# The front of the mixer: the first modulation step's rows ahead of the turns of the meta tokens and of the C array on TensorE

## The chip, the cores and the metric

The kernel runs on one core of one Trainium2 chip. Everything is float32, in part split into two parts of lower precision for TensorE. The metric is the device time of one execution in microseconds (us). A core has five engines, each with an instruction stream of its own, which it works off in the written order: TensorE (PE, matmuls; PEld is its weight load), VectorE (DVE), ScalarE (ACT), GpSimd (POOL) and SyncE (SP, here only an issuer of DMAs). They wait for each other by semaphores.

## The reference

The program is two transformer blocks one after the other over 256 tokens of width 1024. The change lies in the first microseconds of the first one, ahead of its state-space mixer. What is computed there:

```python
shift1, scale1, gate1, shift2, scale2, gate2 = jnp.split(silu(c) @ ada_w[0] + ada_b[0], 6, axis=-1)
h = rms_norm(x, norm1_g) * (1 + scale1) + shift1
# s5_mixer(h): discretise 64 groups x 64 complex states
dt = exp(log_dt);  ab = exp(lam * dt);  bb = ((ab - 1) / lam) * b      # per group
# scan over tokens: s_t = ab * s_(t-1) + bb @ u_t ;  y_t = Re(c @ s_t) + d_skip * u_t
# then gelu(y) * sigmoid(gelu(y) @ w_glu + b_glu), the gate, the feed-forward block
# second block: 16 meta tokens are put ahead of the 256 tokens (h = concat([meta, x]))
```

`silu(c) @ ada_w[0]` is a vector (1024) times a matrix 1024 x 6144. Its first 4 x 512 columns are shift1 and scale1, and the mixer can't start without them.

## The kernel before, in words

All of it is one program with hand-written order: a block of Python for each engine, and semaphores `S["..."]` between them. The front of the mixer does four things side by side.

**The modulation.** `ada_w` comes in units of 1024 x 256 (1 MB each) through a ring of four slots, `RING`, issued by SP in the order of use (`take`, line 433). The first four units are issued at once; unit u after that waits until `unit_done` says that unit u - 4 has been used. Two units make one step of 512 columns: `ada_rows(s)` on TensorE multiplies them with `CACT` (silu of c, broadcast to 32 columns) into bank 4 of PSUM, eight matmuls for each unit (the trace shows two records for each float32 matmul of this kind), and each half waits for its own unit. ScalarE's `row_copy(s)` (line 681) brings the row to SBUF, `ada_cols(s)` on TensorE turns it into columns in bank 7. DVE adds the bias (`modulation(0, 16)`, line 1201) when four steps are through.

**The norm.** `stat(0)` on TensorE sums the squares of x, ScalarE's `std(0)` (lines 547 to 550) makes the reciprocal root, DVE's `scaled(0)` (line 986) and ScalarE's `shift(0)` (line 572) make h.

**The C array and the meta tokens.** GpSimd issues the DMAs of `s5_b` and `s5_c` (lines 482, 486), SP and ScalarE the others. TensorE turns the 16 meta tokens (eight transposes, line 2061, into bank 6) and C (16 transposes, line 2067, into banks 0 to 3, after the semaphore `cm_loaded`). ScalarE's `c_compact` copies both out (line 691, and line 697 four times).

**The powers of B.** DVE multiplies B by the powers of lambda, k = 0 to 3 (lines 1262 to 1267), into two alternating pairs of buffers; ScalarE's `b_blocks(k)` (line 712, four copies) spreads them to block-diagonal form and so frees the buffers, TensorE's `bt_of(k)` (line 2085, 16 transposes) turns them, ScalarE's `bt_out(k)` copies them out. DVE's product for k = 2 waits for `b_blocks(0)`, the one for k = 3 for `b_blocks(1)`. Behind the powers DVE makes the angle tables (lines 1271 to 1278), then `modulation`, `scaled(0)`, and everything further of the mixer.

ScalarE's order in this stretch is: c_compact, b_blocks(0), row_copy(0), std(0), b_blocks(1), a table load, row_copy(1), bt_out(0), b_blocks(2), and so on. The names `b_u(kt)` (input products, eight of them, four ahead of ada_rows(5) and four behind ada_rows(6)), `turned_in` (line 1324, DVE's product of their result with the cosines and sines), `states` (lines 1337 and 1338) and `y_of(kt)` are the parts of the scan over the tokens that follow. A matmul written through a helper has line 1746 in the profile, whichever step it belongs to.

Of the kernel before, what the change touches and what calls it, by code (L numbers as in the profile page):

```python
# [101 lines left out]
def build(nc, A, out):  # L102
# [4 lines left out]
    with ctx:  # L107
# [3 lines left out]
        def sem(name):  # L111
            return ctx.enter_context(nc.semaphore(name))
# [223 lines left out]
        def width(u):  # L336
            _, a, b = UNITS[u]
            if _ != "ffn":
                return a * b
            d = u - AT[a] - 2 * (FT // 2)  # L340
            return KT * 256 if d < 0 else down_unit(d)
# [5 lines left out]
        def slot(u, kts, cols):  # L347
            return RING[:, u % SLOTS, 0:kts * cols].rearrange("p (k c) -> p k c", c=cols)
# [17 lines left out]
        S = {n: sem(n) for n in names}  # L366
# [29 lines left out]
        def ada_unit(s):  # L396

            if s < ADA_FRONT:
                return 2 * s
            n = 2 * (s - ADA_LAST)  # L400
            return AT["ada_gap"] + n if n < 4 else AT["ada_late"] + n - 4
# [121 lines left out]
        def _(act):  # L523
# [382 lines left out]
            for tt, (_, rows) in enumerate(KEYS[0:2]):  # L906
                nc.scalar.activation(V2[0:rows, tt, :], PS[0:rows, tt, :], ACT.Copy, scale=RC[0:rows, tt:tt + 1]).then_inc(S["v2_copied"], 1)
# [836 lines left out]
        def _(pe):  # L1744
            def mm(o, lhsT, rhs, start, stop):
                return nc.tensor.matmul(o, lhsT, rhs, start=start, stop=stop)  # L1746

            def loaded(u, i=None):

                n = 16 * (u // SLOTS + 1)  # L1750
                pe.wait_ge(w_loaded[u % SLOTS], n if i is None else i * 16 + n)

            def stat(n):

                T = N_TOK[n]
                if n in SUMMED:
                    pe.wait_ge(S["norm_sum"], 3 * SUMMED.index(n) + 3)
                    for m in range(2):
                        ins = mm(PS[:, STAT_BANK[n], 0:T], ones1024, SQ[:, m, 0:T], m == 0, m == 1)
                    ins.then_inc(S["norm_stat"], 1)  # L1760
                    return
                for m in range(KT):
                    pe.wait_ge(S["norm_sq"], KT * n + m + 1)
                    ins = mm(PS[:, STAT_BANK[n], 0:T], ones1024, SQ[:, m, 0:T], m == 0, m == KT - 1)
                ins.then_inc(S["norm_stat"], 1)
# [48 lines left out]
            def ada_rows(s):  # L1814

                if s >= 1 and not ADA_FIRST < s < ADA_FRONT:
                    pe.wait_ge(S["row_copied"], s if s < ADA_FRONT else s - len(ADA_FFN0))
                if ADA_FIRST <= s < ADA_FRONT:
                    u, j, n = ada_unit(s), s - ADA_FIRST, ADA_FRONT - ADA_FIRST
                    loaded(u)  # L1820
                    loaded(u + 1)
                    w = RING[:, u % SLOTS:u % SLOTS + 2, 0:KT * 256].rearrange("p h (k c) -> p k h c", c=256)
                    for k in range(KT):
                        g = slice(32 * (k % 4), 32 * (k % 4) + n)
                        ins = mm(PS[g, 4, :], HOT[:, k, 5 - j:11 - j], w[:, k, :, :], j == 0 and k < 4, j == n - 1 and k >= 4)
                    ins.then_inc(S["unit_done"], 2)
                    return
                for h in range(2):
                    u = ada_unit(s) + h
                    loaded(u)  # L1830
                    w = slot(u, KT, 256)
                    b, c0 = 4 if s < ADA_FRONT else 7, h * 256
                    for k in range(KT):
                        g = slice(32 * (k % 4), 32 * (k % 4) + 32)
                        ins = mm(PS[g, b, c0:c0 + 256], CACT[:, k:k + 1].broadcast_to([P, 32]), w[:, k, :], k < 4, k >= 4)
                    ins.then_inc(S["unit_done"], 1)
# [217 lines left out]
            for i, r in enumerate((6, 7, 9, 11, 15, 5, 16, 13)):  # L2054
                ins = nc.tensor.transpose(PS[:, 6, i * PAIRS:(i + 1) * PAIRS], LROW[0:PAIRS, r, :], ident[0:PAIRS, 0:PAIRS])
            ins.then_inc(S["lam_ready"], 1)
            pe.wait_ge(S["meta_loaded"], 16)
            pe.wait_ge(S["lam_used"], 1)
            meta = SG[0:NMETA, :, :, :].rearrange("p a b c -> p (a b c)")
# [6 lines left out]
                for k in range(KT):  # L2066
                    ins = nc.tensor.transpose(PS[:, 2 * i + k // 4, (k % 4) * P:(k % 4 + 1) * P], CRAW[:, i, k, :], ident)  # L2067
            ins.then_inc(S["ct_ready"], 1)
            pe.wait_ge(S["cexp_ready"], 1)
            ada_rows(0)  # L2070
            stat(0)
            ada_cols(0)
            ada_rows(1)
# [406 lines left out]
```

## Time and profile before

Three runs: 1291.48, 1291.85 (median) and 1293.08 us. The profile is of one execution. Its own total time is not listed apart; its span, from the first to the last instruction, is 1291.0 us, so that at most some 2 us of a run lie around it.

| | before |
|---|---|
| span | 1291.0 us |
| TensorE matmul busy | 1246.7 us (97%) |
| VectorE busy | 857.8 us (66%) |
| ScalarE busy | 604.6 us (47%) |
| GpSimd busy | 50.7 us (4%) |
| chain that ended last, by engine | PE 86%, DVE 6%, DMA 3%, ACT 3%, issue 1% |
| mean granted TensorE clock | 0.984 of full speed |
| read from HBM | 244.66 MB |

The clock 1.00 is TensorE's level of 2.4 GHz, 0.50 the one of 1.2 GHz. The 97% is a mean over the whole program, in which the long feed-forward stages weigh most; in the first 60 us TensorE is busy for 41.9 us only. "Idle before, releaser" in a row is the time for which the engine stood still just ahead of it, and what ended that.

### The profile page before, as it was taken

What the parts mean: (1) busy time and instruction counts of PE and PEld (TensorE: products, weight loads), DVE (VectorE), ACT (ScalarE), POOL (GpSimd) and SP (SyncE); (2) the same over time, 40 slices, a digit from 0 to 9 for tenths busy, and PEclk for the clock granted to TensorE, in tenths of its full rate; (3) what the DMA queues carried; (4) which work ended last, traced back from release to release, by engine and by line L of the source; (5) the groups of instructions that cost most, each with busy time, mean ns of one, the idle gap of its engine ahead of it and who ended that gap; (6) DMA issues with size and microseconds to landing.
All of it is one profiled execution on the core that took longest, in us unless ns stands there. A gap on an engine that the chain in (4) does not pass through costs nothing.

```text
span 1291.0 us, 25331 instructions
## 1 busy us (share of the span) xinstructions
PE 1246.7 (97%) x10936; PEld 1164.8 (90%) x10936; DVE 857.8 (66%) x1173; ACT 604.6 (47%) x781; POOL 50.7 (4%) x67
## 2 busy tenths in 40 slices
PE   5889899999999999999999999999999999999997
PEld 4668799999966489999999999999998999999997
DVE  6999678887537766768556655447459666666443
ACT  5845543433335565543345434336334545544342
POOL 5300000100000000000000000000000000000000
PEclk8979999999999999999999999999999999999998
DMA  9975478987652928655565554455455443655452
GB/s 263 310 229 177 152 250 299 327 294 258 213 180 91 299 80 281 215 176 167 162 206 182 174 184 147 156 187 158 137 164 158 137 131 131 200 191 193 143 179 74
DMA packets 219704, 247.01 MB, mean 191 GB/s; under 512 B 5872, under 2 KB 209088, under 8 KB 219616
## 3 DMA queue, kind: packets, MB, share of 16 engines
q1 hardware_dynamic: 211616, 218.63, 53.0%
q0 software_dynamic: 7648, 26.86, 6.2%
q8 instruction: 68, 1.11, 0.4%
q10 hardware_dynamic: 352, 0.23, 0.1%
q14 instruction: 20, 0.16, 0.0%
HBM read 244.66 MB, written 1.05 MB: 190 GB/s over the span
## 4 chain that ended last, share of the span: by engine, by line
PE 86%; DVE 6%; DMA 3%; ACT 3%; issue 1%; POOL 0%; DVEq 0%; ACTq 0%; POOLq 0%
PE PS L1746 85%; DMA ARENA<-in_s_c_im 1%; ACT PARTS L592 1%; DMA RING<-in_ffn_w_gate 1%; DVE ARENA L1154 1%; DMA RING<-in_w_in 1%; DMA RING<-in_ada_w 0%; DMA RING<-in_mla_w_uq 0%; DVE X L1158 0%; ACT ARENA L712 0%; DVE PARTS L1012 0%; PE PS L2375 0%; DVE ARENA L1324 0%; DVE WL L1034 0%; PE PS L2067 0%
## 5 line engine op out<-in xcount | busy, mean ns | idle before, releaser
L1746 PE MATMUL PS<-PARTS 128*128 128x256 f32 (+3 forms) x3608 | 839.9, 283 | 0.0
L1746 PEld LDWEIGHTS PS<-PARTS 128*128 128x128 f32 (+1 forms) x3608 | 619.4, 189 | 1.4 <-issue 0.9
L1034 DVE TENSOR_TENSOR WL<-RING,PARTS 128x2048 fp32r<-128x2048 f32 (+2 forms) x189 | 387.4, 2053 | 242.5 <-ACT PARTS L592 241.9
L1746 PE MATMUL PS<-HH,WL 128*128 128x256 f32 (+3 forms) x1832 | 520.8, 284 | 3.1 <-ACT SG L789 1.0
L1746 PE MATMUL PS<-HH,PARTS 128*128 128x256 f32 (+3 forms) x1832 | 518.6, 283 | 0.0
L592 ACT CAST PARTS<-RING 128x2048 fp32r<-128x2048 f32 (+2 forms) x189 | 324.2, 1717 | 302.1 <-DMA RING<-in_w_ffn_out 68.0
L1746 PEld LDWEIGHTS PS<-HH,WL 128*128 128x128 f32 (+1 forms) x1832 | 345.1, 188 | 9.1 <-issue 4.9
L1746 PEld LDWEIGHTS PS<-HH,PARTS 128*128 128x128 f32 (+1 forms) x1832 | 344.3, 188 | 0.4
L1746 PE MATMUL PS<-PARTS,WL 128*128 128x256 f32 (+1 forms) x832 | 236.7, 285 | 0.8 <-DVE PARTS L1645 0.5
L1746 PEld LDWEIGHTS PS<-PARTS,WL 128*128 128x128 f32 x832 | 158.1, 190 | 2.6 <-issue 2.0
L1746 PE MATMUL PS<-ARENA 128*32 128x63 f32 (+8 forms) x864 | 59.9, 272 | 4.7 <-issue 3.3
L1746 PEld LDWEIGHTS PS<-ARENA 128*32 128x32 f32 (+4 forms) x864 | 39.5, 128 | 23.5 <-issue 14.2
L1056 DVE SCALAR_TENSOR_TENSOR ARENA<-ARENA,CACT 128x512 f32<-128x512 f32 x63 | 47.3, 751 | 2.1
L1087 DVE TENSOR_TENSOR SQ<-PS,RSTD 128x512 f32<-128x512 f32 (+1 forms) x33 | 23.1, 698 | 33.8 <-PE PS L1746 33.8
L614 ACT ACTIVATE SG<-SG 128x544 f32<-128x544 f32 (+1 forms) x22 | 14.2, 645 | 59.0 <-DVE SG L1081 59.0
L618 ACT CAST PARTS<-SG 128x512 fp32r<-128x512 f32 (+3 forms) x44 | 27.5, 626 | 24.3 <-DVE SG L1072 11.2
L1746 PEld LDWEIGHTS PS<-H,ARENA 32*128 32x128 f32 (+1 forms) x576 | 31.2, 251 | 7.3 <-issue 4.7
L1746 PE MATMUL PS<-H,ARENA 32*128 32x64 f32 (+4 forms) x576 | 33.5, 344 | 3.7 <-DVE ARENA L1324 3.7
L1098 DVE TENSOR_TENSOR PARTS<-SG,PARTS 128x512 fp32r<-128x512 f32 (+3 forms) x44 | 30.5, 693 | 0.0
L1746 PE MATMUL PS<-SQ,CN 128*128 128x256 f32 (+2 forms) x106 | 25.7, 388 | 4.7 <-DVE SQ L1024 2.3
L612 ACT ACTIVATE SG<-SG,SMALL 128x256 f32<-128x256 f32 x22 | 10.0, 502 | 42.7 <-DVE SG L1081 42.7
L1746 PEld LDWEIGHTS PS<-SQ,CN 128*128 128x128 f32 (+1 forms) x106 | 19.0, 188 | 9.2 <-DVE SQ L1024 2.7
(348 smaller groups left out, 992.7 us busy)
## 6 DMA issues: line engine op xcount, KB each, us to landing
RING<-in_w_ffn_in SPq DMA_DIRECT2D x44, 1024.0 KB, 5.1
RING<-in_ada_w SPq DMA_DIRECT2D x32, 1024.0 KB, 8.9
RING<-in_ffn_w_gate SPq DMA_DIRECT2D x22, 1024.0 KB, 5.5
RING<-in_ffn_w_up SPq DMA_DIRECT2D x22, 1024.0 KB, 5.4
RING<-in_w_in SPq DMA_DIRECT2D x20, 1024.0 KB, 5.3
ARENA<-in_ada_w POOLq DMA_DIRECT2D x16, 1024.0 KB, 7.3
RING<-in_ffn_w_down SPq DMA_DIRECT2D x16, 768.0 KB, 4.7
RING<-in_w_ffn_out SPq DMA_DIRECT2D x16, 768.0 KB, 4.2
```

Of the source, the lines that this page charges most:

```text
L592: nc.scalar.copy(WH[:, u % SLOTS, 0:w], RING[:, u % SLOTS, 0:w]).then_inc(S["w_hi"], 1)
L612: ins = nc.scalar.activation(SG[:, p, t, 0:T], SG[:, p, t, 0:T], ACT.Silu, bias=GB[:, p, t:t + 1])
L614: ins = nc.scalar.activation(SG[:, p, :, 0:T], SG[:, p, :, 0:T], ACT.Silu)
L618: nc.scalar.copy(HIDHP[:, j, :, 0:T], SG[:, p, :, 0:T]).then_inc(S["hid_hi"], 1)
L1034: V.tensor_tensor(WL[:, u % SLOTS, 0:w], RING[:, u % SLOTS, 0:w], WH[:, u % SLOTS, 0:w].bitcast(fp32), SUB)\
L1056: ins = V.scalar_tensor_tensor(acc, ADW[:, n % 3, k % 4, :], CACT[:, k:k + 1], acc, MUL, ADD)
L1087: V.tensor_tensor(up, PS[:, 4 * p + 2:4 * p + 4, 0:T], by_token, MUL).then_inc(S["up_read"], 1)
L1098: V.tensor_tensor(HIDLP[:, j, :, 0:T], SG[:, p, :, 0:T], HIDHP[:, j, :, 0:T].bitcast(fp32), SUB)\
L1154: V.scalar_tensor_tensor(y[:, m, :], y[:, m, :], GH[:, k, m:m + 1], RSTD[:, 0:T], MUL, MUL)\
L1746: return nc.tensor.matmul(o, lhsT, rhs, start=start, stop=stop)
```

## The change

TensorE's step `ada_rows(0)` with its wait for `cexp_ready` stood behind the turns of the meta tokens and of C. It now stands ahead of both. Nothing is added or left out on any engine.

```diff
             ins.then_inc(S["lam_ready"], 1)
+            pe.wait_ge(S["cexp_ready"], 1)
+            ada_rows(0)
             pe.wait_ge(S["meta_loaded"], 16)
             pe.wait_ge(S["lam_used"], 1)
             meta = SG[0:NMETA, :, :, :].rearrange("p a b c -> p (a b c)")
...
                 for k in range(KT):
                     ins = nc.tensor.transpose(PS[:, 2 * i + k // 4, (k % 4) * P:(k % 4 + 1) * P], CRAW[:, i, k, :], ident)
             ins.then_inc(S["ct_ready"], 1)
-            pe.wait_ge(S["cexp_ready"], 1)
-            ada_rows(0)
             stat(0)
             ada_cols(0)
             ada_rows(1)
```

TensorE's order at this place, as the difference between the two programs. The names are: SQ in the first row the rows of x as loaded, H the rows of lambda, SG the meta tokens, ARENA (128x128) the C array, RING with CACT the 16 matmuls of `ada_rows(0)`, SQ in the last rows the squares of the norm.

```order
 L2050 MATMUL PS<-CN,SQ 128x128 x16
 L2055 MATMUL PS<-CN,H 128x32 x8
-L2061 MATMUL PS<-CN,SG 128x16 x8
-L2067 MATMUL PS<-CN,ARENA 128x128 x16
 L1746 MATMUL PS<-RING,CACT 32x256 x16
+L2063 MATMUL PS<-CN,SG 128x16 x8
+L2069 MATMUL PS<-CN,ARENA 128x128 x16
 L1746 MATMUL PS<-SQ,CN 128x256 x8
 L1746 MATMUL PS<-CN,ARENA 128x1 x4
```

The 24 transposes of the meta tokens and of C moved behind the 16 matmuls of `ada_rows(0)`, and so behind what these wait for.

The same place of TensorE in the changed program, with the waits of each instruction (`w_loaded0` and `w_loaded1` are the landings of the first and of the second unit, `cm_loaded` that of C):

```order
L1746 MATMUL PS<-RING,CACT 32x256 [waits w_loaded0,cexp_ready]
L1746 MATMUL PS<-RING,CACT 32x256 x7
L1746 MATMUL PS<-RING,CACT 32x256 [waits w_loaded1]
L1746 MATMUL PS<-RING,CACT 32x256 x7
L2063 MATMUL PS<-CN,SG 128x16 [waits lam_used,meta_loaded]
L2063 MATMUL PS<-CN,SG 128x16 x7
L2069 MATMUL PS<-CN,ARENA 128x128 [waits res_ready,cm_loaded]
L2069 MATMUL PS<-CN,ARENA 128x128 x15
L1746 MATMUL PS<-SQ,CN 128x256 [waits norm_sq] x8
```

The waits moved with their instructions; the first transpose of the meta tokens now stands behind the wait for the second unit.

ScalarE's order is the same in both programs. This is what stands on it at the copies of the meta tokens (X) and of C (SG); ARENA<-ARENA,CN four times is one b_blocks, ARENA<-PS 128x512 a row_copy:

```order
L691 COPY X<-PS 128x8x16 [waits meta_ready]
L697 ACTIVATE SG<-PS 64x512 [waits ct_ready]
L697 ACTIVATE SG<-PS 64x512 x3
L712 ACTIVATE ARENA<-ARENA,CN 128x32x16 [waits b_pow]
L712 ACTIVATE ARENA<-ARENA,CN 128x32x16
L712 ACTIVATE ARENA<-ARENA,CN 128x32x16 [waits b_pow]
L712 ACTIVATE ARENA<-ARENA,CN 128x32x16
L681 COPY ARENA<-PS 128x512 [waits unit_done]
L547 ACT_TABLE_LOAD
L549 ACTIVATE STD<-PS,CN 128x256 [waits norm_stat]
L550 ACTIVATE RSTD<-STD 128x256 [waits act_step]
L712 ACTIVATE ARENA<-ARENA,CN 128x32x16 [waits b_pow]
```

Nothing moved here: what stands behind the waits for the two turns stood behind them before. The orders of VectorE, GpSimd and SP are the same as well.

## Rows read from the trace of the kernel before

**Rows 1.** The page: its first line.

```profile
span 1291.0 us, 25331 instructions
```

**Rows 2.** Chain of waits, first 150 us: start us, us, what.

```profile
7.47 12.24 DMA ARENA<-in_s_c_im
...
19.76 3.69 PE PS L2067 x16
...
23.47 0.59 ACT SG L697
...
31.30 2.46 ACT ARENA L712 x4
...
33.79 1.24 DVE ARENA L1265
...
50.28 0.43 DVE VEC L1282
...
69.15 27.00 PE PS L1746 x507
```

**Rows 3.** Timeline, TensorE, 0 to 60 us: start, duration, line, operation, idle before.

```profile
17.87 1.00 PE L2061 MATMUL PS<-CN,SG 16*128 16x16 f32 x8 [0.93 <-DVE ARENA L1224]
19.76 3.68 PE L2067 MATMUL PS<-CN,ARENA 128*128 128x128 f32 x16 [0.89 <-DMA ARENA<-in_s_c_im]
23.36 2.56 PE L1746 MATMUL PS<-RING,CACT 128*32 128x256 f32 x32
25.86 3.72 PE L1746 MATMUL PS<-SQ,CN 128*128 128x256 f32 x16
...
30.29 1.07 PE L1746 MATMUL PS<-RING,CACT 128*32 128x256 f32 x16
...
34.28 1.97 PE L2085 MATMUL PS<-CN,ARENA 128*128 128x128 f32 x16
...
45.31 1.93 PE L1746 MATMUL PS<-RING,CACT 128*32 128x256 f32 x16 [1.27 <-DMA RING<-in_ada_w]
...
49.65 0.95 PE L1746 MATMUL PS<-CN,ARENA 128*128 128x1 f32 x8
```

**Rows 4.** DMA issues, SP: KB each, us from issue to landing; window 1.6 to 1.7.

```profile
RING<-in_ada_w SPq DMA_DIRECT2D x1, 1024.0 KB, 18.7
```

**Rows 5.** The same view, window 2.3 to 2.4: the second unit.

```profile
RING<-in_ada_w SPq DMA_DIRECT2D x1, 1024.0 KB, 22.2
```

**Rows 6.** Timeline, SP: the issues of units 0, 1, and 4 with 5.

```profile
1.67 0.46 SPq L433 DMA_DIRECT2D RING<-in_ada_w  x1
...
2.17 0.59 SPq L433 DMA_DIRECT2D RING<-in_ada_w  x1
...
25.13 3.80 SPq L433 DMA_DIRECT2D RING<-in_ada_w  x2
```

**Rows 7.** Timeline, TensorE's weight loads (PEld), 24 to 26 us.

```profile
24.65 0.80 PEld L1746 LDWEIGHTS PS<-RING,CACT 128*32 128x32 f32 x16 [0.23 <-DMA RING<-in_ada_w]
```

**Rows 8.** Windows: busy us (instructions) of each engine, granted clock, DMA share, GB/s.

```profile
22.00:24.00 2.00, 2.00 (x15) 1.43 (x17) 1.97 (x4) 0.53 (x1) 0.00 (x0) 0.50 1.11 382
24.00:26.00 2.00, 2.00 (x33) 0.85 (x22) 1.97 (x4) 1.94 (x5) 0.00 (x0) 0.83 1.02 365
...
48.00:50.00 2.00, 2.00 (x18) 2.00 (x17) 1.97 (x2) 1.03 (x2) 0.00 (x0) 0.85 1.09 347
...
68.00:70.00 2.00, 0.85 (x17) 0.99 (x20) 2.00 (x4) 0.00 (x0) 0.00 (x0) 0.77 1.10 350
```

**Rows 9.** Timeline, TensorE, 54 to 120 us: b_u and the last y_of.

```profile
54.16 7.72 PE L1746 MATMUL PS<-H,ARENA 32*128 32x64 f32 x256
...
69.15 13.93 PE L1746 MATMUL PS<-H,ARENA 32*128 32x64 f32 x256 [3.72 <-DVE ARENA L1324]
...
117.82 1.48 PE L1746 MATMUL PS<-H,ARENA 128*128 128x256 f32 x8
```

**Rows 10.** Timeline, VectorE, end of the last states(7).

```profile
115.16 0.42 DVE L1338 TENSOR_TENSOR ARENA<-ARENA 128x256 f32<-128x256 f32 x1
```

## The prediction, on record before the changed kernel was run

> **What bounds the kernel now.** I read the chain of waits first, since the share of busy time is a mean over long matmul stages that the change doesn't touch; then the timelines of TensorE, ScalarE and VectorE over the first 60 us; then the landings of the first units; then the granted clock by windows.
>
> In the front no single engine is the bound; the chain goes from one to the next [rows 2]. It stands on the landing of the C array, 7.47 + 12.24 = 19.7 us. Then TensorE turns C (19.76, 3.69 us), ScalarE copies C out from 23.47, and works without a pause through b_blocks(0), row_copy(0), std(0) and b_blocks(1), whose start is at 31.30 and whose end 31.30 + 2.46 = 33.76. VectorE's product for k = 3 has waited for this end and starts at 33.79. From there VectorE is the chain: the rest of the product, 14 us of angle tables, and at 50.28 the copy of the bias rows. Between 33.79 and 50.28 are 16.5 us without a pause. Behind it follow the modulation, h, and from 69.15 the products and the scan on TensorE. So a microsecond that the end of the C turns is later is, by the order of ScalarE, a microsecond at 33.79 and one at 50.28.
>
> The modulation is beside this chain, but close. The step that moves ran at 23.36 for 2.56 us [rows 3]. Its units were issued at 1.67 and 2.17 [rows 6] and landed 18.7 and 22.2 us after their issue [rows 4, 5]: at 20.4 and at 24.4. TensorE's weight load shows the second of them as a wait of 0.23 us that ends at 24.65 [rows 7]. Thus the step stood just where its weights came, and what it waited for cost nearly nothing. The four steps that VectorE needs end with ada_cols(3) at 49.65 + 0.95 = 50.60 [rows 3], ahead of the end of VectorE's copy at 50.28 + 0.43 = 50.71 [rows 2] by 0.1 us only: the two chains are level there.
>
> **The change, part by part.** TensorE reaches the place at 17.87 - 0.93 = 16.94 us [rows 3]. Three things happen there.
>
> *The first half of ada_rows(0)* waits for the first unit until 20.4. Its price at the low clock is that of 45.31, 1.93 us for 16 records, mostly at 0.50 [rows 3, 8]; so it ends at 22.4. Its wait covers the places where the meta turns (17.87) and the start of the C turns (19.76) stood.
>
> *The second half* waits for the second unit until 24.65 [rows 7]. The meta tokens, there since 17.87, and C, there since 19.7, stand behind this wait. The half costs 1.07 us at the full clock (30.29) and 1.93 us at the low one (45.31) [rows 3].
>
> *Then the 24 transposes.* The meta turns took 1.00 us at the low clock, about 0.5 us at the full one (half; an estimate). The C turns took 3.68 us at the low clock [rows 3, 8]; 16 transposes of the same shape took 1.97 us at the full one (34.28) [rows 3]. They ended at 19.76 + 3.68 = 23.44.
>
> So the end of the C turns is bounded: 24.65 + 1.07 + 0.5 + 1.97 = 28.2 if all of it has the full clock, and 24.65 + 1.93 + 1.00 + 3.68 = 31.3 if none has. That is later than 23.44 by 4.8 or by 7.8 us. Which? TensorE was at 0.50 from 22 to 24 us, and a mean of 0.83 over 24 to 26 means that the clock rose at 24.7 [rows 8]; it had been busy since 19.76, for 4.9 us. Later it was busy from 45.31 and the clock rose at 48.6 (mean 0.85 over 48 to 50), after 3.3 us [rows 3, 8]. In the changed order TensorE stands idle from 16.9 to 20.4 and from 22.4 to 24.65, and is busy from then on: with the two delays seen the rise would come between 27.9 and 29.5, both within the C turns, which start at 24.65 + 1.93 + 1.00 = 27.6. With the early rise 1 or 2 of 16 transposes are slow and they end at 29.7, with the late one 8 are, and they end at 30.5. I take 30.1, that is 6.65 us later.
>
> The Trainium skill (TensorE: Matmul & The Clock Gate, What's actually happening) says that the throttled clock is the default and that activity releases it. The trace agrees where TensorE comes out of a pause (0.50 at 22 to 24 us). By that rule the half step and the meta turns can't have the full clock, so that it would put the sum between 6 and 7.8 us and not at 4.8.
>
> What is queued behind: on TensorE stat(0), 3.72 us, which ScalarE's std(0) needs. b_blocks(1) stands right behind std(0) and starts 31.30 - 23.44 = 7.9 us after the C turns' end [rows 2]; std's own two instructions take about 1 us of that, so ScalarE asks for stat(0) some 7 us after the C turns. It is hidden with its 3.72 us [rows 3]; were all of it at half the clock, 7.4 us, it would cost 0.5 us more. On ScalarE everything of [rows 2] from 23.47 to 33.76 moves as a block, 10.3 us, because it has no pause in it. VectorE waits at k = 2 and at k = 3 and starts the second half of k = 3 at 33.79 + 6.65 = 40.4 us. Its 16.5 us to the copy of the bias rows follow, which is then at 56.9 and not at 50.28.
>
> *What is earlier:* unit_done of the first half comes at 22.4, so SP issues unit 4 at 22.4 and not at 25.13 [rows 6]. That is worth nothing: the DMA share is 1.0 to 1.1 in the windows from 22 us on [rows 8], so the queue has work already, and ada_rows(1) has to wait for row_copy(0), which goes with ScalarE's block. Step by step, with landings no closer than 3.0 us (1 MB at 350 GB/s [rows 8]) and ScalarE's order, I get ada_cols(3) at some 53.5, 3 us later than before and 3.5 us ahead of VectorE. So the modulation is off the path, and one side of the tie at 50.7 goes.
>
> *After 57 us* VectorE's order is unchanged, and b_u(4) on TensorE waits for it as before (a pause of 3.72 us ahead of 69.15 [rows 9], which becomes longer). I find no pause on the path afterwards that ends by something that isn't itself moved: the loads of the feed-forward weights are issued as TensorE frees the slots, and GpSimd's as y is ready. So the whole delay is carried to the end.
>
> The sum: span 1291.0 [rows 1] + 6.65 = 1297.7. The span is 0.85 us under the median of the three runs, 1291.85, which becomes **1298.5 us**, slower by 0.5%. Its own range is 1297.7 to 1299.3.
>
> **The rivals.**
>
> *A. The ring is refilled earlier and the front becomes faster.* TensorE is idle in part from 16.9 to 19.76 and the step of 2.1 to 3.9 us could lie there, unit 4 be issued 2.7 us earlier, and the tie at 50.7 be released on one side. It decides by one number: the landing of the second unit, which must be at 18 us or before, so that the C turns still start at 19.76. Then nothing is late, and the gain is at most those 2.7 us, less what VectorE's side of the tie keeps, as it holds 50.7 by itself: 1289.2 to 1291.9, say 1291. Against it is the landing at 24.4 [rows 5, 6]; a run in which it is 6 us earlier isn't shown.
>
> *B. The delay is smaller: full clock or an earlier landing.* All at the full clock gives 4.8 us, 1296.6; each us by which the second unit lands before 24.4 takes off one more.
>
> *C. The clock falls ahead of the first input products.* 256 records of b_u cost 7.72 us at 54.16 with the clock at full and 13.93 us at 69.15 at 0.50, to which it fell at about 69.1 (mean 0.77 over 68 to 70) after the pause of 3.72 us [rows 8, 9]. In the changed kernel TensorE has done ada_rows(4) some 1.5 us before h comes, a new pause. If the clock falls in it, the first four products last 6.2 us longer; the pause ahead of 69.15 absorbs 3.7 us and more of that for TensorE, but VectorE's products need the first four's end, which I put at 72.6 against 70.7: 2 us more, 1300.5.
>
> *D. The clock doesn't fall ahead of the second four.* TensorE then has 6.2 us in hand from 76 us on. The scan on VectorE gives back most: its last states end at 115.16 + 0.42 = 115.6 and the last y starts at 117.82 [rows 9, 10], so 2.2 us can be gained: 1298.5 - 2.2 = 1296.3. Against it: the pause is longer now, 5.5 against 3.72 us, and the clock fell in the shorter one.
>
> *E. The delay is absorbed later on*, by a load or a stage whose start isn't tied to the front. The chain shows none; it would give 1292 to 1293.
>
> **How the numbers follow.** Forecast 0.60 (1298.5), B 0.12 (1296.6), C 0.11 (1300.5), D 0.09 (1296.3), A 0.04 (1291), E 0.04 (1292.5). The range 1295.0 to 1300.9 holds the forecast, B, D and most of C, and leaves out A, E, an end of C with the low clock everywhere, and a B with a much earlier landing, together less than 2 in 10. What a measurement of this kernel can tell from no change is about 0.2%, 2.6 us, so slower means above 1294.4: forecast, B, C and D, less a little for B's tail, 0.91; within 0.2%: E and most of A, 0.06; faster 0.03.
>
> **What would show it.** In the changed profile: the first half of ada_rows(0) at 20.4, the second at 24.65, the meta turns at about 26.6 to 26.8, the C turns with an end at 29.7 to 30.5, ScalarE's pause ahead of line 697's copies 6 to 7 us longer, VectorE's k = 3 product ahead of the tables at about 40.4 with a wait of some 1.5 us before it and one of some 5 us at k = 2, ada_cols(3) some us before VectorE asks for it, and the same distance from VectorE's bias copy to the end as before. I am wrong if C is turned before the second unit lands, if the copy of the bias rows comes before 54 us, or if its delay isn't found again at 120 us, at the start of the first split matmuls.

## The result

| | before | changed |
|---|---|---|
| median of five runs | 1291.85 us (1291.05 to 1296.95) | 1303.9 us (1300.04 to 1307.67) |
| ratio of the runs | | 1.0077, 95% interval 1.0056 to 1.0099 |
| span of the profiled execution | 1291.0 us | 1301.5 us |
| mean granted clock | 0.984 | 0.982 |

The change makes the kernel slower by about 10 us (1.0077 of 1293, 7 to 13 us by the interval); the forecast was 6.65 us, 1298.5, and its range ended at 1300.9. The sign and the place were right, the size was not. Three executions far from all others, two of the kernel before (2434.69 and 2434.90 us) and one with its pause filled (1738.51 us), are left out of the ratios below.

The page of the changed kernel, first lines and chain:

```profile
span 1301.5 us, 25331 instructions
...
PE 1255.3 (96%) x10936; PEld 1170.2 (90%) x10936; DVE 857.9 (66%) x1173; ACT 603.7 (46%) x781; POOL 48.7 (4%) x67
```

The same instructions, and TensorE is busy 8.6 us longer with them: its pace is lower somewhere, beside whatever it waits for. The chain of waits of the first 150 us (start, duration, what), to be laid beside [rows 2]:

```profile
2.17 22.16 DMA RING<-in_ada_w
...
24.38 1.94 PE PS L1746 x16
26.31 0.96 PE PS L2063 x8
27.27 3.62 PE PS L2069 x16
...
30.92 0.59 ACT SG L697
...
38.74 2.46 ACT ARENA L712 x4
...
41.23 1.24 DVE ARENA L1265
...
57.76 0.43 DVE VEC L1282
...
59.79 23.00 PE PS L1746 x416
82.78 2.90 issue
85.69 21.06 PE PS L1746 x379
```

The chain no longer stands on the landing of C but on that of the second weight unit, which is where it was before (24.3). Each piece from the C turns to VectorE's copy of the bias rows has the duration it had in [rows 2] and is 7.4 to 7.5 us later (30.92 for 23.47, 41.23 for 33.79, 57.76 for 50.28). But behind it are things that weren't there: b_u is on the chain from its very start at 59.79, and it is interrupted for 2.90 us at 82.78.

TensorE's timeline of the changed kernel beside [rows 3] (start, duration, operation, idle before):

```profile
21.67 1.93 PE L1746 MATMUL PS<-RING,CACT 128*32 128x256 f32 x16 [4.49 <-DMA RING<-in_ada_w]
24.38 1.94 PE L1746 MATMUL PS<-RING,CACT 128*32 128x256 f32 x16 [0.77 <-DMA RING<-in_ada_w]
26.24 1.03 PE L2063 MATMUL PS<-CN,SG 16*128 16x16 f32 x8
27.20 3.67 PE L2069 MATMUL PS<-CN,ARENA 128*128 128x128 f32 x16
30.67 4.65 PE L1746 MATMUL PS<-SQ,CN 128*128 128x256 f32 x16
```

And beside [rows 9]:

```profile
59.79 13.73 PE L1746 MATMUL PS<-H,ARENA 32*128 32x64 f32 x256 [2.32 <-ACT H L572]
73.44 5.42 PE L1746 MATMUL PS<-RING 128*6 128x512 f32 x32
78.80 3.99 PE L1746 MATMUL PS<-H,ARENA 32*128 32x64 f32 x128
85.69 7.11 PE L1746 MATMUL PS<-H,ARENA 32*128 32x64 f32 x128 [2.90 <-issue]
92.73 6.01 PE L1746 MATMUL PS<-RING 128*6 128x512 f32 x32
```

The first four b_u took 7.72 us before and take 13.73 now, after a pause of 2.32 us that wasn't there. The second four take 3.99 + 2.90 + 7.11 = 14.0, as before in total (13.93), but made up in another way: half of them at the high pace, then a stall, then the low pace.

Milestones of the profiled executions, in us. "copy" is the start of VectorE's copy of the bias rows, "b_u end" the end of the eight input products, "split" the first split matmul of the glu:

| kernel | C turns end | copy | b_u end | split | copy to split |
|---|---|---|---|---|---|
| before | 23.44 | 50.28 | 83.08 | 120.25 | 70.0 |
| changed | 30.87 | 57.76 | 92.80 | 130.85 | 73.1 |
| changed minus before | 7.4 | 7.5 | 9.7 | 10.6 | 3.1 |

So 7.5 of the 10.5 us of span come from the front, and 3.1 from the stage between the copy and the first split matmul, where the two programs are the same. Behind the split matmul both take the same 1170.7 us.

### The profile page after: what moved, and what is told of

It is laid out like the page before. It is cut to its first block, busy times and chain, and to the rows that moved or that the text cites. A ratio compares the mean times of both kernels' runs of the same rounds, so it can differ in the third digit from the quotient of the medians.

```text
span 1301.5 us, 25331 instructions
## 1 busy us (share of the span) xinstructions
PE 1255.3 (96%) x10936; PEld 1170.2 (90%) x10936; DVE 857.9 (66%) x1173; ACT 603.7 (46%) x781; POOL 48.7 (4%) x67
## 3 DMA queue, kind: packets, MB, share of 16 engines
HBM read 244.66 MB, written 1.05 MB: 189 GB/s over the span
## 4 chain that ended last, share of the span: by engine, by line
PE 87%; DVE 4%; DMA 4%; ACT 3%; issue 1%; SPq 0%; DVEq 0%; ACTq 0%
PE PS L1746 86%; DMA RING<-in_ada_w 2%; ACT PARTS L592 1%; DMA RING<-in_ffn_w_gate 1%; DVE ARENA L1154 1%; DMA RING<-in_mla_w_uq 0%; DVE X L1158 0%; DMA RING<-in_w_in 0%; ACT ARENA L712 0%; DVE PARTS L1012 0%; PE PS L2375 0%; DVE WL L1034 0%; PE PS L2069 0%; DVE SQ L995 0%; DVE PARTS L1003 0%
## 5 line engine op out<-in xcount | busy, mean ns | idle before, releaser
L1746 PEld LDWEIGHTS PS<-H,ARENA 32*128 32x128 f32 (+1 forms) x576 | 34.8, 281 | 9.2 <-issue 4.1
L1746 PE MATMUL PS<-H,ARENA 32*128 32x64 f32 (+4 forms) x576 | 37.4, 369 | 5.2 <-issue 2.9
```

## The experiments

The theory after the result had two parts. W: the in-order wait for the second unit holds the C turns back, and ScalarE's unbroken block and VectorE carry that on. K: some 3 us more come from TensorE's pace behind it, out of the pause ahead of b_u. The main rival S: the new place of the step, with the changed refills of the ring, costs by itself. All ratios below are against the kernel before on the same chip, with 95% intervals; 0.1% is 1.3 us.

### Only the wait moves

```diff
+            pe.wait_ge(S["cexp_ready"], 1)
+            loaded(0)
+            loaded(1)
             pe.wait_ge(S["meta_loaded"], 16)
```

Against the kernel before; ada_rows(0) stays where it was.

> The order of before, but TensorE waits for both first units ahead of the turns of the meta tokens; ada_rows(0) itself stays behind the C turns. Theory W (the wait for the second unit holds C back, and ScalarE and VectorE carry that on): the meta turns start at 24.4, the C turns end at 24.4 + 1.0 + 3.7 = 29.1 instead of 23.4, VectorE's copy of the bias rows is at 56 instead of 50.3, and the time is 1297.5 with the first products at the full clock, up to 1300.5 with the low one. Rival S (what costs is the step's work in that place and the changed order of the ring's refills, not the wait): the time of before, 1292, to 1293.

Measured: 1302.19 us, ratio 1.0065 (1.0036 to 1.0093). TensorE:

```profile
24.69 1.00 PE L2064 MATMUL PS<-CN,SG 16*128 16x16 f32 x8 [7.50 <-issue]
25.62 3.67 PE L2070 MATMUL PS<-CN,ARENA 128*128 128x128 f32 x16
```

The 7.50 us ahead of the meta turns are where the added waits stand; the profile names no releaser for them. The meta turns start at 24.69 and the C turns end at 29.29, copy at 56.14, as W says. Rival S falls: with not one instruction of the step moved, most of the loss is there. In time it is 8.4 us (4.7 to 12.0) for 5.9 us in the front.

### Only the first half of the step goes ahead

```diff
+            pe.wait_ge(S["cexp_ready"], 1)
+            ada_rows(0, (0,))
             pe.wait_ge(S["meta_loaded"], 16)
...
             ins.then_inc(S["ct_ready"], 1)
+            ada_rows(0, (1,))
```

Against the kernel before.

> Only the first half of ada_rows(0) (first unit) goes ahead of the turns, the second half stays behind the C turns. Theory W: the first unit lands at 20.4 to 21.6, its half takes 1.93, the C turns end at 27 to 28.2 (+3.6 to +4.8), VectorE's copy comes at 54 to 55, and the time is 1295.5 to 1299.5, by whether the clock is low in the first products. Rival S: half the step gives half of the 12 us, 1298, and SP's issue of unit 4 at 23.6 instead of 25.1 takes 1 us off.

Measured: 1298.92 us, ratio 1.0053 (1.0035 to 1.0071). TensorE:

```profile
21.27 1.94 PE L1746 MATMUL PS<-RING,CACT 128*32 128x256 f32 x16 [4.08 <-DMA RING<-in_ada_w]
24.10 3.67 PE L2069 MATMUL PS<-CN,ARENA 128*128 128x128 f32 x16
```

The C turns end at 27.77, copy at 54.67, 4.4 us later. The time fits both theories; the place of the delay is W's. Unit 0 comes before unit 1, and the delay is the shorter wait.

### Filling the pause ahead of the first input products

```diff
             ada_rows(4)
+            pe.wait_ge(S["norm_std"], 1)
+            keep_warm(5, 5)
             for kt in range(4):
```

Against the changed kernel.

> The changed kernel, with five extra matmuls of 128x256 into a free bank behind ada_rows(4), in the pause of 2.3 us ahead of the first input products. Theory K (some 2 to 3 us of the loss are the low clock in the first four products, 13.7 instead of 7.7 us, which comes from that pause): the four products take 7.7 us, b_u(4) starts 2 to 3 us earlier, the time is 1301. If the low clock there costs nothing, because VectorE sets the start of the second four: 1304, as the changed kernel.

Measured: 1302.58 us, ratio 1.0081 (1.006 to 1.0103), for 1.0077 of the changed kernel: no gain that the intervals show. The clock did stay up at first, but:

```profile
57.40 2.43 PE L1746 MATMUL PS<-CN 128*128 128x256 f32 x10
59.79 4.68 PE L1746 MATMUL PS<-H,ARENA 32*128 32x64 f32 x152
66.27 5.82 PE L1746 MATMUL PS<-H,ARENA 32*128 32x64 f32 x104 [1.80 <-issue]
72.02 5.48 PE L1746 MATMUL PS<-RING 128*6 128x512 f32 x32
77.43 3.74 PE L1746 MATMUL PS<-H,ARENA 32*128 32x64 f32 x118
84.21 7.94 PE L1746 MATMUL PS<-H,ARENA 32*128 32x64 f32 x138 [3.04 <-issue]
```

152 records ran at the high pace (31 ns each), then there is a stall of 1.80 us that waits for nothing the profile shows, and the rest ran at the low pace. The whole of the first four took 12.3 us and not 7.7, and b_u(4) starts 19.7 us after the copy, for 21.0 in the changed kernel. So the clock ahead of the first four is worth 1.4 us there, and the split matmul at 130.60 has 0.25 of them left. K as I had put it (the clock alone) falls: there is a second thing that holds TensorE.

### Raising the clock ahead of the turns

```diff
             ins.then_inc(S["lam_ready"], 1)
+            keep_warm(8, 5)
             pe.wait_ge(S["cexp_ready"], 1)
             ada_rows(0)
```

Against the changed kernel.

> The changed kernel, with eight extra matmuls of 128x256 ahead of ada_rows(0), while TensorE waits for the first unit. Theory: the 7.4 us that the C turns end later are 4.8 us of waiting and 2.6 us of low clock in what follows the wait; with the clock raised ahead the second half of the step, the meta turns and the C turns take 1.07 + 0.5 + 1.97 us, the C turns end at 28.2, and the time is 1301 to 1301.5. Rival: the clock falls again in the wait for the second unit, the C turns end at 30.9 as in the changed kernel, 1304.

Measured: 1304.92 us, ratio 1.0079 (1.0058 to 1.0099). In the front it did what the theory says:

```profile
24.40 1.07 PE L1746 MATMUL PS<-RING,CACT 128*32 128x256 f32 x16 [0.98 <-DMA RING<-in_ada_w]
25.40 0.67 PE L2064 MATMUL PS<-CN,SG 16*128 16x16 f32 x8
26.00 1.97 PE L2070 MATMUL PS<-CN,ARENA 128*128 128x128 f32 x16
```

The C turns end at 27.97 and the copy is at 54.80. So the 7.4 us of the changed kernel are 4.5 of waiting and 2.9 of low clock. But the median shows nothing of these 3 us. In its profiled execution they are lost again in two later places: between copy and split it takes 74.4 us, and TensorE waits 2.9 us for VectorE ahead of a turn of the modulation in the first feed-forward block, a wait that the trace of before doesn't have. The two intervals are each 0.2% wide to either side, so that they don't exclude a gain of 3 us (0.23%) either; what became of it stays open.

### ScalarE alone is held up

```diff
                 act.wait_ge(S["ct_ready"], 1)
+                for _ in range(15):
+                    link(nc.scalar.activation(STD[:, 0:336], CN[:, 0:336], ACT.Copy))
```

Against the kernel before: TensorE's order is untouched and C is turned at 23.39. Later the same with 4 and with 30 activations.

> The order of before on every engine; ScalarE alone is held up by 15 extra activations ahead of its copies of C, some 7 us. Theory W2 (any delay of ScalarE's block at 23.5 us costs more than itself: 7 us in the front, and 2 to 3 us after it, because TensorE, whose modulation steps aren't late, then has a pause ahead of the first input products, falls to the low clock there and fetches instructions where it had a pause before): VectorE's copy of the bias rows at 57 to 58, the end of the second four products 9 to 10 us later than before, the time 9 to 11 us longer than before. Rival R (the extra 3 us come from the new order of the rows and of the ring's refills on TensorE): copy at 57 to 58, but only 7 us longer in the end.

> The order of before, with 4 extra activations on ScalarE ahead of its copies of C, some 2.1 us (15 of them made VectorE's copy of the bias rows 7.7 us later). Theory W2 (a delay of d costs d plus a fixed 2 to 3 us, once TensorE has a pause ahead of the first input products and fetches instructions beside full queues): 4 to 5 us over before, 0.3 to 0.4%. Rival P (the loss is in proportion to the delay, about 1.3 us for each): 2.7 us, 0.2%.

> The same with 30 extra activations, some 15.4 us. Theory W2: 17.5 to 18.5 us over before, 1.35 to 1.42%. Rival P: 20 us, 1.55%.

| extra activations | copy | later by | ratio | in us |
|---|---|---|---|---|
| 4 | 52.36 | 2.1 | 1.0029 (1.0010 to 1.0048) | 3.8 |
| 15 | 57.97 | 7.7 | 1.0074 (1.0048 to 1.0100) | 9.6 |
| 30 | 66.49 | 16.2 | 1.0134 (1.0109 to 1.0160) | 17.3 |

The last column is the ratio times the median of before. With 15 activations the copy is where the changed kernel has it, and so is the time; the split matmul is at 131.03, for 130.85 in the changed kernel. So a loss of this size comes without the new order, and rival R falls by the trace; its 7 us (1.0054) alone would be within the interval.

But it doesn't come by the way that W2 gives. The end of the second four is at 91.08, 8.0 us later than before and not 9 to 10, and b_u(4) starts 19.1 us after the copy (18.9 before); the extra time lies behind the eight products. With 30 activations the stage from copy to split takes 70.3 us, as before, so that a late start doesn't always bring it.

Over the three doses the time grows by 13.5 us for 14.1 us of delay, about one for one, with 1 to 2 us on top that don't grow. That is nearer to W2 than to rival P, but the intervals hold both: P's 20 us (1.55%) at 30 activations is within 1.0109 to 1.0160, and the 1 to 2 us on top are within the interval of each single ratio.

### Filling the pause of the kernel before

```diff
             ada_rows(5)
             ada_rows(6)
+            pe.wait_ge(S["norm_std"], 1)
+            keep_warm(7, 5)
             for kt in range(4, KT):
```

Against the kernel before.

> The kernel before with seven extra matmuls of 128x256 into a free bank behind ada_rows(6), in the pause of 3.7 us ahead of the second four input products. Theory K: the clock stays at full, these products take 7.7 instead of 13.9 us, TensorE reaches the taps 6 us earlier, the scan on VectorE gives back all but 2 us: 2 us faster than before. Rival F (TensorE fetches instructions in that pause; the extra matmuls take the cover away, and a stall of 2.4 to 3.3 us as in the changed kernel stands in the products, and the clock falls with it): no change, or up to 1 us slower.

Measured: 1296.33 us, ratio 1.0017 (1.0003 to 1.0031), 2.2 us more. The stall of rival F is there in the profiled execution (which took 1303.88 us, 7.5 more than the median):

```profile
70.11 4.66 PE L1746 MATMUL PS<-H,ARENA 32*128 32x64 f32 x114 [1.88 <-DVE ARENA L1324]
76.79 7.95 PE L1746 MATMUL PS<-H,ARENA 32*128 32x64 f32 x142 [2.02 <-issue]
```

The high pace lasts for 114 records, then comes a stall of 2.02 us, then the low pace: 14.6 us for the 256, against 13.93 with the low clock throughout [rows 9]. So a high clock at the start of the second four, which I had priced at 6.2 us, gains nothing here: the stall takes the gain of the first half of them, and the clock that falls in the stall that of the second.

### The first two units made small

```diff
+        for _u in range(2):
+            UNITS[_u] = (UNITS[_u][0][:, 0:1, :], 1, 256)
...
-                        ... CACT[:, k:k + 1].broadcast_to([P, 32]), w[:, k, :], k < 4, k >= 4)
+                        ... CACT[:, k:k + 1].broadcast_to([P, 32]), w[:, 0 if s == 0 else k, :], k < 4, k >= 4)
```

The same edit in the order of before (control) and in the changed order. Both leave out seven of the eight row blocks of the first modulation step, so their result is not that of the reference; they serve for their times alone.

> The order of before; of the first two units only the first of eight row blocks is loaded and used eight times (the modulation's first 512 columns are left out in part), so both land before 17 us, and 1.75 MB less traffic stands in the queues. C lands earlier, at 15 to 18, the C turns end at 22 to 23.4, and the time is 0 to 1.5 us under before; it is the control of the next kernel.

> The changed order with the same small first two units. Rival A of the prediction (with the weights there in time the change costs nothing and the earlier refill of the ring gains up to 2.7 us): the time of the small control or up to 2.7 us under it. Theory W: the wait is gone, but the step's own 3.9 us at the low clock (two halves of 1.93) still stand ahead of the C turns, so that these end 2 to 3 us later than in the control, and the time is 2 to 4 us over it.

Measured: control 1296.3 us, ratio 1.0018 (1.0003 to 1.0034); changed order 1296.17 us, ratio 1.0023 (1.0002 to 1.0043). With the weights there in time the order makes no difference that these runs show; the two intervals leave room for some 3 us either way. The two lines of TensorE:

```profile
17.11 3.64 PE L1748 MATMUL PS<-RING,CACT 128*32 128x256 f32 x32
20.69 0.84 PE L2065 MATMUL PS<-CN,SG 16*128 16x16 f32 x8
21.45 1.97 PE L2071 MATMUL PS<-CN,ARENA 128*128 128x128 f32 x16
```

The step stands ahead for 3.64 us, but the clock has risen by its end, and the C turns take 1.97 us and not 3.67: they end at 23.42, in the control at 23.91. My expectation of 2 to 4 us was wrong by this, and rival A's gain of up to 2.7 us from the earlier refill doesn't show. The control has its copy at 50.82, and its first products have the pause of 2.33 us and the low pace (13.93 us) of the changed kernel; copy to split is 72.7 us. So this slower form of the stage comes also without any delay of the front, when TensorE's modulation steps are early.

### The ring's loads held back during the second four

```diff
+                if u == 14:
+                    sp.wait_ge(S["bu_ready"], 5)
                 view, kts, cols = UNITS[u]
```

In SP's loop over the units, once in the changed kernel, once in the kernel before together with the filled pause.

> The changed kernel; SP holds the ring's units 14 to 17 back until the fifth of the input products is done, so that no load of weights stands in the queues while TensorE runs the second four. Theory F (the stall of 2.9 us at 82.8 is TensorE's instruction fetch behind those loads, and the low clock behind it follows from it): no stall there, the second four end near 87 instead of 92.8, the units land by 94, ada_rows(8) waits for them a little, the taps start 2 to 3 us earlier, 1300 to 1301. Rival: the stall is still there, and holding back costs what the loads are later, 1304 to 1306.

> The kernel before with both: the seven extra matmuls in the pause ahead of the second four products, and the same hold of units 14 to 17. Theory F and K together: no stall and the full clock, the second four last 7.7 us instead of 13.9, the taps start 2 to 4 us earlier, and 1 to 2 us are left in the end, as the scan on VectorE takes the rest: 1 to 2 us under before. Rival: as with the extra matmuls alone, 0.1 to 0.2% over before.

Measured: 1305.33 us, ratio 1.0086 (1.0063 to 1.0108), and 1300.79 us, ratio 1.0056 (1.0034 to 1.0079). Both slower than the kernel before, and both traces show what I was after. TensorE of the first:

```profile
77.72 7.86 PE L1748 MATMUL PS<-H,ARENA 32*128 32x64 f32 x255 [0.48 <-DVE ARENA L1326]
88.60 0.47 PE L1748 MATMUL PS<-H,ARENA 32*128 32x64 f32 x1 [3.01 <-issue]
95.31 3.58 PE L1748 MATMUL PS<-RING 128*6 128x512 f32 x16 [2.21 <-DMA RING<-in_ada_w]
```

And of the second, with the same stall beside the loads:

```profile
69.19 7.64 PE L1748 MATMUL PS<-H,ARENA 32*128 32x64 f32 x241 [1.16 <-DVE ARENA L1326]
79.98 0.72 PE L1748 MATMUL PS<-H,ARENA 32*128 32x64 f32 x15 [3.14 <-issue]
```

In the first, SP issued the loads from 79.89 on. The stall at record 128 of the changed kernel is gone, 255 records run at the high pace, and the stall of 3.01 us comes at record 256, now beside the loads. So the stall goes with loads in the queues. The second four took 11.3 us for 14.0; with b_u(4) 1.1 us earlier in this execution, b_u ends 3.7 us earlier (89.07 for 92.80). The rows of steps 7 and 8 gave this back as waits for their late units. No kernel here is faster than the kernel before.

## Why the prediction missed

**Right, by its steps.** The second unit's landing decides (24.38 for the forecast 24.65). ScalarE's block is carried on as one piece of 10.3 us (30.92 to 41.20). VectorE waits 6.07 us at k = 2 and 1.48 at k = 3 (forecast 5 and 1.5). The earlier refill of the ring shows no gain (the small units). The modulation leaves the path: ada_cols(3) ends at 52.65 + 1.05 = 53.70 (forecast 53.5), 4 us ahead of VectorE. The first half of the step starts at 21.67 and not at 20.4, which the wait for the second unit hides.

**The first term that was too small: the end of the C turns.** I took 30.1, between bounds of 28.2 and 31.3; it is 30.87, near the upper one. I had let the clock rise after 3.3 to 4.9 us of work. It rose later, within stat(0), which takes 4.65 us and not 3.72 as in [rows 3]; the whole of the C turns had the low pace, 3.67 us for 1.97. That is 0.8 us of the miss. With the clock raised ahead, the same pieces took 1.07, 0.67 and 1.97 us, so that the size of the clock's part is shown.

**The step that failed: "So the whole delay is carried to the end", with nothing added to it.** From the copy to the first split matmul the kernel before takes 70.0 us, the changed kernel 73.1. I had seen the mechanism as rival C with a chance of 0.11 and 2 us: the pause ahead of b_u (2.32 us) and the clock falling in it. It came. VectorE waited 1.83 us for TensorE at `turned_in`, and b_u(4) starts 21.0 us after the copy instead of 18.9. So C's price was right and its chance far too low. The rows of steps 7 and 8 at a longer low clock add 0.9 (6.01 us; 5.14 before).

**What I hadn't seen at all: the instructions.** I had read that nothing on the path afterwards pauses by itself. The chain of before has two pauses that I passed over:

```profile
96.15 1.29 issue
...
111.83 1.98 issue
```

The changed kernel has a larger one, 2.90 us in the second four. A packet of the instruction queue arrives within it, and only there between 82 and 85.6 us (the view of the queues, window 83 to 83.5: packets, MB, share of 16 engines):

```profile
q8 instruction: 1, 0.02, 14.1%
```

By the trace's records this packet runs from 83.13 to 84.26 us, and TensorE goes on at 85.69. The same holds for each of the 15 such stalls within b_u in all traces here: one packet ends within the stall, and the stall (1.6 to 3.3 us) is over 1.3 to 1.6 us later. When the packet comes depends on the loads. After the start of b_u(4) it took 4.2 us in the kernel before (73.31) and 4.3 in the changed one (83.13), both beside loads, and 1.1 us where the loads were held back (78.85 for 77.72). From the start of b_u(4) to the end of the stall it is 3.99 + 2.90 = 6.9 us in the changed kernel, and 6.4 to 7.2 us in the other executions with this stall and the loads not held back; 128 records without it take 3.9 us. At the low clock they take 13.93 / 2 = 7.0 us by themselves, and no stall is seen: the packet has come by then. That is why rival D's condition, a high clock at the start of the second four, came in the changed kernel (granted clock 1.00 from 78 to 82 us) and gained nothing: the total is 14.0 us for 13.9 before. So the stall adds next to nothing to the loss of the changed kernel; it takes away what a high clock could gain.

Loads in the queues don't bring a stall each time. The first four of the kernel before ran through at the high pace, 7.72 us for 256 records. Their packet came at 55.54, in a stretch in which the queues were less than full; the loads were back from 56 us on (windows of before, the last two columns are DMA share and GB/s):

```profile
54.00:56.00 2.00, 2.00 (x68) 1.84 (x67) 2.00 (x3) 2.00 (x6) 2.00 (x2) 1.00 0.65 203
56.00:58.00 2.00, 2.00 (x80) 2.00 (x76) 2.00 (x3) 2.00 (x5) 2.00 (x1) 1.00 1.03 335
```

The Trainium skill (Runtime: NRT & Kernel Launch, Instruction fetch mechanics) says that the sequencer fetches the next block of 256 instructions by a DMA queue of its own and that crossing to it is mostly hidden. 256 instructions are 128 matmuls with their weight loads, and the stall after 128 records agrees with that; that it is hidden doesn't hold where the packet comes beside loads and the matmuls run at the high pace, 1.6 to 3.3 us here.

**The base.** I took the profiled execution of before for one that took the median, 0.85 us more than its span. The changed kernel's profiled execution took 1303.34 us for a span of 1301.5, so 1.84 us lie around the span, and by that the profiled execution of before took some 1292.8 (an estimate). Worked from there the forecast would have been 1299.5. One us of the miss is this.

Together: 6.65 + 0.8 (C turns) + 2.2 + 0.9 (the stage behind) = 10.6, for the 10.5 us between the spans. The miss of the median, 1303.9 - 1298.5 = 5.4, is then 0.8 + 3.1 + 1.0 for the base + 0.56, by which the changed kernel's median is above its profiled execution. The medians of the five runs differ by 12.05 us, which is within what the interval allows (up to 13).

**What is shown, and what is not.** That the wait and not the moved work makes most of the loss is shown by the kernel in which only the wait moves. That a late mixer loses more than it is late is supported, not proved: in the changed kernel and in five experiments (wait alone, half step, 4, 15 and 30 activations) the ratio gives 1 to 2.5 us more than the copy is later, but taken one by one only the interval of the half step excludes zero, and by 0.1 us. Nor is it a fixed sum, nor of one make. The same stage in the profiled executions, with the same instructions in all of them, in us:

| kernel | copy to b_u(4) | b_u(4) to b_u end | b_u end to split | copy to split |
|---|---|---|---|---|
| before | 18.9 | 13.9 | 37.2 | 70.0 |
| changed | 21.0 | 14.0 | 38.0 | 73.1 |
| wait alone | 19.5 | 13.6 | 40.6 | 73.8 |
| half step | 21.0 | 13.6 | 35.9 | 70.5 |
| clock raised | 20.1 | 14.8 | 39.4 | 74.4 |
| 4 activations | 19.2 | 13.9 | 40.3 | 73.4 |
| 15 activations | 19.1 | 14.0 | 40.0 | 73.1 |
| 30 activations | 20.1 | 13.6 | 36.6 | 70.3 |
| small units, control | 21.2 | 14.3 | 37.3 | 72.7 |
| small units, changed order | 19.8 | 13.7 | 36.1 | 69.6 |

The 2.2 us ahead of b_u(4) are those of the changed kernel's profiled execution; with the wait alone and with 15 activations the extra time lies behind the eight products, and its cause there is open. Behind the split matmul the executions of this table differ as well, from 1168.7 to 1175.0 us. That the stage depends on how the falls of the clock, the fetches of instructions and the loads meet is my reading of these traces, not shown by an experiment of its own. There is one trace of the kernel before, so whether its 70.0 us are its rule or a good execution is open too; I took them for the rule. The range ended 2.4 us above the forecast, less than this stage alone added (3.1), while the five runs of before spread over 5.9 us and those of the changed kernel over 7.6.

## What to carry to other kernels

A step that waits for a load, moved ahead of others on an in-order engine, makes everything behind it wait for that load: compare the landing with the time at which the next waits are over, not the engine's idle time ahead. The 1.8 us of pauses here were no room, since the weights came 4.9 us after C. Where a whole chain behind is one unbroken block on another engine, each microsecond reaches the end of that block (7.4 us at the C turns, 7.5 at the copy), and to the forecast belongs what the spread of the stage behind allows: one trace of before shows one execution of it.

## What the runs showed of the hardware

- TensorE's instructions can come late where loads of weights fill the queues: stalls of 1.6 to 3.3 us in b_u, each ending 1.3 to 1.6 us behind the end of a packet of the instruction queue. With the loads held back there was none at the same record, and the packet came 1.1 us after the start of b_u(4), not 4.2 to 4.3.
- There a high clock buys nothing: the second four took 14.6 us with the pause filled by extra matmuls, 13.93 us at the low clock throughout.
- The granted clock of a window can be at odds with the pace. In the changed kernel it reads 1.00 (third column from the end) while the C turns ran at the low pace, 3.67 us for 16 transposes that take 1.97 at the full one:

```profile
26.00:28.00 2.00, 2.00 (x16) 1.72 (x13) 1.97 (x4) 0.27 (x1) 0.00 (x0) 1.00 1.09 350
28.00:30.00 2.00, 2.00 (x11) 2.00 (x10) 1.83 (x2) 0.00 (x0) 0.00 (x0) 1.00 1.10 349
```

  The durations of like instructions are the surer sign.
- Sixteen transposes and a step of small matmuls after a pause ran at the low level for all of 24.4 to 30.9 us (3.67 us for the transposes); with eight matmuls of 128x256 ahead the same work ran at the full one (1.97 us).
